# Attention layers of a decoder step: statistics combined behind the samples' keys, cache slots reordered, five tiles of o written early

### Which function is being tuned?

```python
def mixer_a(h, w_in, w_out, pos, bufs):
    qkv = (h @ w_in).reshape(B, T, N_GROUPS_A, 3, HG_A, HD_A)
    for g, (window, dil) in enumerate(A_GROUPS):   # (128,1) (512,4) (2048,16)
        q, k, v = rope(qkv[:, :, g, 0], pos), rope(qkv[:, :, g, 1], pos), qkv[:, :, g, 2]
        if bufs is None:
            o, lse = dilated_window_prompt(q, k, v, window, dil)
        else:
            o, lse, nbuf = dilated_window_sample(q, k, v, bufs[g], window, dil)
        ...
    wts = jax.nn.softmax(jnp.stack(lses, axis=2), axis=2)
    o = (jnp.stack(outs, axis=2) * wts[..., None]).reshape(B, T, A_OUT)
    return o.astype(h.dtype) @ w_out, new_bufs
```

### What does the change do?

The prompts' statistics of a group are written to memory and read back as soon as that group is done, so only the third group's remain after the ninth unit. VectorE takes `sample_mask(0)` to `(3)` and `weights(0)` ahead of its wait for them, and ScalarE's two exponentials for them move behind the last key copy. `turn_o` moves from between the keys to around the values and uses the two banks of `acc[:, 1]` in turn. The two slots outside `act_hi` now hold key units 2 and 3 instead of 0 and 1, and the other loads wait for `acc_ready` instead of `evac_done`. ScalarE writes the first five tiles of the prompts' high halves after the first batch's values, since the slots that lie over them are free by then.

```diff
                 s_kT = lsb("s_kT", [P, 4, PAIRS, 512])
                 s_mask = lsb("s_mask", [P, S_KEYS + 2 * NG * NS])
                 s_kv1 = lsb("s_kv1", [P, 4, 384])
-        s_kv = [work["s_kv0"][:, :, :], s_kv1[:, :, :]] + [work["s_kv"][:, j, :, :] for j in range(KV_SLOTS - KV_EARLY)]
+        s_kv = [work["s_kv"][:, j, :, :] for j in range(KV_SLOTS - KV_EARLY)]
+        s_kv[KV_EARLY:KV_EARLY] = [work["s_kv0"][:, :, :], s_kv1[:, :, :]]
+        OHI_EARLY = KV_EARLY * 4 * 384 // TOK
         a_zero, a_swapped, a_rope = sem("a_zero"), sem("a_swapped"), sem("a_rope")
         a_kT, a_vT, a_kcopy, a_vcopy = sem("a_kT"), sem("a_vT"), sem("a_kcopy"), sem("a_vcopy")
         a_kout, a_vout, a_nout = sem("a_kout"), sem("a_vout"), sem("a_nout")
...
                         else:
                             sp.dma_start(new_p[a, 0].rearrange("(i r) c h d -> i r c (h d)", r=QT)[:, :, c, hc], src[:, u % 2, :, :]).then_inc(out, 16)
 
+                def stats_out(g):
+                    sp.dma_start(scratch1[a].rearrange("(i r) c -> i r c", r=QT)[:, :, (g - 1) * 12:g * 12], a_st[:, g, :, :]).then_inc(a_bounce, 16)
+
+                def stats_back(g):
+                    sp.dma_start(a_stx1[:, :, (g - 1) * 12:g * 12],
+                                 scratch1[a].rearrange("(b p) c -> p b c", p=P)[:, :, (g - 1) * 12:g * 12]).then_inc(a_bounce, 16)
+
                 for u in range(NU + 1):
                     if u < NU:
                         for p in range(max(3, 3 * u + 2), 3 * u + 5):
                             sp_weights(sp, WeightTile("a_in", l, p))
+                    if u == PAIRS + 1:
+                        sp.wait_ge(a_probs, 18 * n + 6)
+                        sp.dma_start(scratch0[a].rearrange("(b p) c -> p b c", p=P), a_st[:, 0, :, :]).then_inc(a_bounce, 16)
+                    if u == PAIRS + 2:
+                        sp.wait_ge(a_bounce, 96 * n + 16)
+                        sp.dma_start(a_stx0[:, :, :], scratch0[a].rearrange("(i r) c -> i r c", r=QT)).then_inc(a_bounce, 16)
+                    if u == 2 * PAIRS + 1:
+                        sp.wait_ge(a_probs, 18 * n + 12)
+                        stats_out(1)
+                    if u == 2 * PAIRS + 2:
+                        sp.wait_ge(a_bounce, 96 * n + 48)
+                        stats_back(1)
                     if u == NU:
                         sp.wait_ge(a_probs, 18 * (n + 1))
-                        sp.dma_start(scratch0[a].rearrange("(b p) c -> p b c", p=P), a_st[:, 0, :, :]).then_inc(a_bounce, 16)
-                        for g in (1, 2):
-                            sp.dma_start(scratch1[a].rearrange("(i r) c -> i r c", r=QT)[:, :, (g - 1) * 12:g * 12], a_st[:, g, :, :]).then_inc(a_bounce, 16)
-                        sp.wait_ge(a_bounce, 80 * n + 48)
-                        sp.dma_start(a_stx0[:, :, :], scratch0[a].rearrange("(i r) c -> i r c", r=QT)).then_inc(a_bounce, 16)
-                        sp.dma_start(a_stx1[:, :, :], scratch1[a].rearrange("(b p) c -> p b c", p=P)).then_inc(a_bounce, 16)
+                        stats_out(2)
                     if u >= 1:
                         prompt_rows(u - 1)
                         if u % PAIRS == 0:
                             sample_rows(u // PAIRS - 1)
 
+                sp.wait_ge(a_bounce, 96 * n + 80)
+                stats_back(2)
                 for p in range(2, 10):
                     sp_weights(sp, WeightTile("a_out", l, p))
                 sp.wait_ge(a_vout, 16 * NU * (n + 1))
...
                 pool.wait_ge(evac_done, base["a_in", l] + A_TILES)
                 if l >= 3:
                     pool.wait_ge(c_stored, 16 * (2 + DEC_B))
-                for i, (kv, (g, batch, bs)) in enumerate(UNITS):
-                    if i == KV_EARLY:
-                        pool.wait_ge(evac_done, base["a_in", l] + NG * A_TILES)
+                for at in range(len(UNITS)):
+                    i = (2, 3, 0, 1)[at] if at < 4 else at
+                    kv, (g, batch, bs) = UNITS[i]
+                    if at == KV_EARLY:
+                        pool.wait_ge(acc_ready, base["a_in", l] + NG * A_TILES)
                     if KV_SLOTS <= i < 12 + KV_SLOTS:
                         pool.wait_ge(s_kTp, 3 * (12 * n + i - KV_SLOTS + 1))
                     elif i >= KV_SLOTS:
...
 
                 def turn_o(f):
                     pe.wait_ge(a_scaled, 3 * n + f // 3 + 1)
-                    if f >= 1:
-                        pe.wait_ge(a_turned, 9 * n + f)
+                    if f >= 2:
+                        pe.wait_ge(a_turned, 9 * n + f - 1)
                     for b in range(QT):
-                        last = nc.tensor.transpose(misc[0][:, b * P:(b + 1) * P], a_o[:, f // 3, b, (f % 3) * P:(f % 3 + 1) * P], ident[:, :])
+                        last = nc.tensor.transpose(acc[:, 1, f % 2, b * P:(b + 1) * P], a_o[:, f // 3, b, (f % 3) * P:(f % 3 + 1) * P], ident[:, :])
                     last.then_inc(a_oT, 1)
 
                 def turn_probs(batch):
...
                 sample_scores(K_STEPS[1])
                 turn_keys(6)
                 sample_scores(K_STEPS[2])
-                turn_o(0)
                 turn_keys(7)
-                turn_o(1)
                 sample_scores(K_STEPS[3])
                 turn_keys(8)
-                turn_o(2)
                 turn_keys(9)
-                turn_o(3)
                 turn_keys(10)
-                turn_o(4)
                 turn_keys(11)
-                turn_o(5)
                 sample_scores(K_STEPS[4])
-                turn_o(6)
-                turn_o(7)
                 sample_scores(K_STEPS[5])
-                turn_o(8)
                 turn_probs(0)
-                pe.wait_ge(a_turned, 9 * (n + 1))
+                pe.wait_ge(s_masked, 6 * (n + 1))
+                turn_o(0)
+                turn_o(1)
 
                 for i, (g, batch, bs) in enumerate(V_UNITS):
+                    if i == 5:
+                        turn_o(2)
                     if i == 6:
+                        turn_o(3)
+                        turn_o(4)
                         turn_probs(batch)
+                        for f in range(5, FT):
+                            turn_o(f)
+                        pe.wait_ge(a_turned, 9 * (n + 1))
                     if i % 6 == 0:
                         pe.wait_ge(s_masked, 6 * n + 5 + batch)
                     unit_wait(12 + i)
...
                             if i >= 4:
                                 act.wait_ge(s_unit, 24 * n + i - 3)
                             nc.scalar.activation(s_kT[:, i % 4, p, :], key_bank(i, p), ACT.Copy).then_inc(s_kTc, 1)
-                    if i == 4:
-                        combine_exp(0, 1, 0, QT * HG)
-                        combine_exp(1, 2, 0, QT * HG)
+                    if i == 11:
+                        combine_exp(1, 1, 0, QT * HG)
+                        combine_exp(2, 2, 0, QT * HG)
                     if i == 7:
-                        combine_exp(2, 0, 0, 1)
+                        combine_exp(0, 0, 0, 1)
                     if i >= 1 and last_of(i - 1):
                         sample_exp(NG * K_UNITS[i - 1][1] + K_UNITS[i - 1][0])
 
...
                     nc.scalar.activation(s_pt[0:NS, batch, 6:8, :], misc[2][0:NS, 2 * P:4 * P].rearrange("p (j n) -> p j n", n=P), ACT.Copy)
                     nc.scalar.activation(s_pt[0:NS, batch, 8, :], misc[3][0:NS, 0:P], ACT.Copy).then_inc(s_ptc, 1)
                 for i, (batch, g) in enumerate(S_ITEMS):
+                    if i == NG:
+                        for f in range(OHI_EARLY):
+                            act.wait_ge(a_turned, 9 * n + f + 1)
+                            nc.scalar.activation(prompt_cols(act_hi, f), turned(f), ACT.Copy).then_inc(a_ohi, 1)
                     done = max(j for j, u in enumerate(V_UNITS) if u[:2] == (g, batch)) + 1
                     act.wait_ge(s_unit, len(UNITS) * n + 12 + done)
                     nc.scalar.activation(s_kT[:, batch, g, 0:GW], sample_bank(batch, g)[:, 0:GW], ACT.Copy).then_inc(s_oc, 1)
...
                     for s in range(2):
                         nc.scalar.activation(sample_cols(act_hi, s, batch, g), sample_out(s, i), ACT.Copy).then_inc(s_hi, 1)
                 act.wait_ge(a_turned, 9 * (n + 1))
-                for f in range(FT):
+                for f in range(OHI_EARLY, FT):
                     nc.scalar.activation(prompt_cols(act_hi, f), turned(f), ACT.Copy).then_inc(a_ohi, 1)
                 for o in range(KD):
                     act_split(act, WeightTile("a_out", l, o + 2))
...
 
                 def turn_back(f):
                     dve.wait_ge(a_oT, 9 * n + f + 1)
-                    nc.vector.tensor_copy(turned(f), misc[0][:, :].rearrange("p (b i) -> p b i", i=P)).then_inc(a_turned, 1)
+                    nc.vector.tensor_copy(turned(f), acc[:, 1, f % 2, :].rearrange("p (b i) -> p b i", i=P)).then_inc(a_turned, 1)
 
                 def weights(batch):
```

(31 more changed lines are left out.)

### Where does the old version spend its time?

How to read it: one execution, slowest core, us unless ns; L and a number is a source line. 1 busy time by engine, 2 the same in 40 slices (tenths; PEclk the granted TensorE clock), 3 DMA queues, 4 the chain that set the end, 5 groups by cost and what they waited for, 6 DMA issues and landing times.

```text
span 3046.6 us, 55234 instructions
## 1 busy us (share of the span) xinstructions
PE 2877.8 (94%) x24167; PEld 2765.3 (91%) x24167; DVE 1386.7 (46%) x1865; ACT 959.3 (31%) x1669; POOL 613.6 (20%) x515
## 2 busy tenths in 40 slices
PE   7997899999999988988999999999999987999998
PEld 6996599999999887858999998999999974999998
DVE  4554443443577434344444354334465544433432
ACT  5553322222233423213222223222235544222222
POOL 0001141222310012103222144112230011412213
PEclk9998899999999988769999999999999997999999
DMA  4336333443332100213453341343333354344342
GB/s 118 88 85 175 120 97 120 126 127 119 104 81 77 50 2 2 57 55 94 127 160 120 119 126 60 120 132 121 119 120 90 85 162 129 96 126 126 120 126 97
DMA packets 440935, 318.38 MB, mean 105 GB/s; under 512 B 17053, under 2 KB 427342, under 8 KB 438359
## 3 DMA queue, kind: packets, MB, share of 16 engines
q1 hardware_dynamic: 430967, 277.10, 30.1%
q0 software_dynamic: 9728, 37.75, 4.0%
HBM read 299.52 MB, written 71.68 MB: 122 GB/s over the span
## 4 chain that ended last, share of the span: by engine, by line
PE 84%; DVE 6%; ACT 3%; DMA 3%; issue 2%; POOL 1%; SPq 1%; ACTq 0%; DVEq 0%; POOLq 0%
PE acc L233 69%; DMA scratch<-a_st 2%; PE misc L1762 1%; PE misc L943 1%; ACT a_sw L1152 1%; PE misc L889 1%; ACT a_p L1108 1%; PE misc L1773 1%; PE acc L1891 1%; PE acc L1082 1%; PE misc L1916 1%; PE acc L1832 1%; PE misc L1830 1%; PE misc L1777 1%; DVE a_t L1240 1%
## 5 line engine op out<-in xcount | busy, mean ns | idle before, releaser
L233 PE MATMUL acc<-act_hi,w_hi 128*128 128x272 f32 x3856 | 818.3, 294 | 24.3 <-DVE act_lo L283 14.0
L233 PE MATMUL acc<-act_hi,w_lo 128*128 128x272 f32 x3856 | 803.5, 290 | 0.0
L233 PE MATMUL acc<-act_lo,w_hi 128*128 128x272 f32 x3856 | 803.2, 290 | 0.0
L218 DVE TENSOR_TENSOR w_lo<-w_raw,w_hi 128x1024 fp32r<-128x1024 f32 (+1 forms) x367 | 585.9, 1596 | 309.4 <-ACT w_hi L211 307.8
L233 PEld LDWEIGHTS acc<-act_hi,w_hi 128*128 128x128 f32 x3856 | 608.9, 190 | 31.8 <-issue 23.7
L233 PEld LDWEIGHTS acc<-act_lo,w_hi 128*128 128x128 f32 x3856 | 610.7, 190 | 0.0
L233 PEld LDWEIGHTS acc<-act_hi,w_lo 128*128 128x128 f32 x3856 | 610.1, 190 | 0.0
L211 ACT ACTIVATE w_hi<-w_raw 128x1024 fp32r<-128x1024 f32 (+1 forms) x367 | 387.8, 1057 | 689.5 <-PE acc L233 628.7
L233 PE MATMUL acc<-h_hi,w_hi 128*128 128x272 f32 x2048 | 425.8, 289 | 0.0
L233 PE MATMUL acc<-h_lo,w_hi 128*128 128x272 f32 x2048 | 422.4, 287 | 0.0
L233 PE MATMUL acc<-h_hi,w_lo 128*128 128x272 f32 x2048 | 422.0, 287 | 0.0
(11 more groups left out here) (378 smaller groups left out, 2567.2 us busy)
## 6 DMA issues: line engine op xcount, KB each, us to landing
w_raw<-mlp_w SPq DMA_DIRECT2D x256, 512.0 KB, 3.9
new_a_kv_s<-cache_a_kv SPq DMA_DIRECT2D x128, 381.0 KB, 4.5
s_kv<-cache_a_kv POOLq DMA_DIRECT2D x40, 768.0 KB, 7.4
w_raw<-a_w_in SPq DMA_DIRECT2D x54, 512.0 KB, 4.0
w_raw<-b_w_in SPq DMA_DIRECT2D x32, 512.0 KB, 4.1
w_raw<-a_w_out SPq DMA_DIRECT2D x16, 576.0 KB, 4.0
s_kv<-cache_a_kv POOLq DMA_DIRECT2D x32, 192.0 KB, 7.9
new_a_kv_s<-cache_a_kv SPq DMA_DIRECT2D x16, 372.0 KB, 4.6
```

The costliest lines, as they stand in the source:

```text
L218: nc.vector.tensor_tensor(w_lo[:, t.slot, 0:t.kt, :], w_raw[:, t.raw, 0:t.kt, :], w_hi[:, t.slot, 0:t.kt, :].bitcast(F32), ALU.subtract).t ...
L233: last = nc.tensor.matmul(acc[:, t.first % 2, s, 0:HALF], w[:, t.slot, k, :], a[:, k, s * HALF:(s + 1) * HALF], start=(k == 0 and i == 0), ...
```

### How long did it take before?

| what | value |
|---|---|
| time, median of 3 runs | 3032.35 us (3027.4 to 3033.57) |
| the profiled execution | 3048.38 us, span 3046.6 us |
| TensorE matmul busy | 2877.8 us, 94% of the span |
| VectorE busy | 1386.7 us, 46% |
| ScalarE busy | 959.3 us, 31% |
| mean DMA rate | 105 GB/s |
| on the chain: TensorE, VectorE, ScalarE, DMA | 84%, 6%, 3%, 3% |
| on the chain: `scratch<-a_st` | 2% |
| granted TensorE clock, layer 3, 2515 to 2521 us | 0.50 |

### Did it help?

The edit saved 0.95% of the run time.

The changed kernel takes 3000.82 us (median of 4 runs, 2996.48 to 3008.8) against 3030.26 us before (4 runs as well): 29.4 us less, a ratio of 0.9905 with a 95% interval of 0.9883 to 0.9928.

The account below looks back on a forecast made before the run. It took a queue of dependencies on the statistics' way through memory as the bound; 16.7 and about 5 us saved, about 1.5 and 4 lost, about 1 regained: about 17 us a layer, 34 in all, 2998 us, between 2984 and 3016.

Parts of the forecast that it names:

- The stop in front of the keys, 16.7 us, is saved: Layers 0 and 3, seventh key unit: TensorE no longer stands still there for the statistics, saving 16.7 us in each layer.
- The loads can follow, and the keys stay bound by TensorE: Layer 3 keys: ten units left load by 2508 us at 273 GB/s; TensorE reaches the last at about 2518 us.
- Turns and scalings that leave the keys save 5 us: Among the samples' keys: turns of o and scalings no longer crowd between them, saving about 5 us a layer.
- The statistics are back before the last masks need them, so that nothing new waits: Behind the keys: the third group's statistics, one write in place of three, return by about 2515 us, before the last masks.
- About 4 us are lost to seven turns between the batches of values: Between the value batches: seven turns of at least 0.44 us, only partly hidden by a 6.72 us load wait, cost about 4 us.
- About 1.5 us are lost because key unit 0 is loaded late: Start of the keys: unit 0, no longer loaded early, takes some 6.7 us to land, costing about 1.5 us a layer.
- The early high halves give back 1 us: Ahead of the output tiles: high halves written early give back about 1 us a layer.

### Why the prediction came out right, and which of its steps missed

The main cause of the outcome is the order of the work. Before, VectorE and ScalarE waited for the prompts' statistics, whose last write to memory alone took 26.88 us in layer 0 and 25.73 us in layer 3, ahead of work that the samples' keys needed, and TensorE stood still for 18.2 and 16.7 us in front of the seventh key unit. With the statistics of all groups written only at the end again, as before the change, and all else of it kept, the kernel took 3002.97 us, a ratio of 0.9904 to before, against 0.9905 for the whole change. With the early writing alone, in the old order, it took 3027.91 us, a ratio of 0.9989 (0.9959 to 1.0019): no gain that the scatter of the runs lets one see. With the slots' new order and the early high halves undone it took 3002.65 us, a ratio of 0.9907. What is left as the cause is the new order on VectorE, ScalarE and TensorE; its three moves (masks and weights ahead of the wait, exponentials behind the last key copy, turns behind the keys) were not run apart.

The forecast was 17 us a layer and 2998 us; the traces show 17.6 us in layer 0 and 11.4 us in layer 3, and the time came to 3000.82 us. Point by point:

- **The stop in front of the keys, 16.7 us, is saved.** It held. From the second to the seventh key unit 28.90 us became 11.55 us in layer 0 (17.4 us less) and 27.36 became 12.74 us in layer 3 (14.6 us less).
- **The loads can follow, and the keys stay bound by TensorE.** The first half held: DMA ran at 292 GB/s from 2440 to 2470 us where it had run at 273 GB/s in the stretch with the stop, and none of TensorE's waits among the keys is for a load. The second half held only in part: TensorE waited 6.7 us in layer 0 and 6.4 us in layer 3 for ScalarE's copies of keys. The longest of these waits, 3.7 us, came with the new order: by the trace the copies stood on ScalarE behind an exponential that waited 3.35 us for the fourth mask, and that mask now stands on VectorE behind the first batch's weights.
- **Turns and scalings that leave the keys save 5 us.** They did leave the keys: from the seventh key unit to the transposes of the first probabilities 29.47 us became 21.48 us in layer 0 (8.0 us less) and 28.96 became 24.10 us in layer 3 (4.9 us less). But the next point takes this back.
- **The statistics are back before the last masks need them, so that nothing new waits.** They were back in time (297.73 us in layer 0, 2467.37 us in layer 3). What failed is the conclusion: the sum has no term for work that stands ahead of the values. Masks 4 and 5 now stand on VectorE behind the combination and two scalings, and the combination waits for exponentials that stand on ScalarE behind the copy of the last key unit, 11.09 us in layer 3. So the values wait: TensorE stood 7.8 and 5.1 us ahead of the first turn of o, and from the first transposes of the probabilities to the first values 2.90 us became 11.33 us in layer 0 and 3.46 became 9.05 us in layer 3, a loss of 8.4 and 5.6 us. (In layer 3 TensorE also paused for 2.0 us among the last scores, for a reason that the trace does not show; both figures of layer 3, this one and the 4.9 us above, would be larger without that.) Taken together, from the seventh key unit to the first values 32.37 us became 32.81 us and 32.42 became 33.15 us: the two scalings and the turns were moved, not hidden, and the 5 us never came. With the scalings cut to a 24th the values started 3.06 us earlier after the last key transpose in both layers, which shows that the scalings are on the path.
- **About 4 us are lost to seven turns between the batches of values.** This net loss did not come: from the first values to the first output tile 29.12 us became 28.47 us and 29.32 became 29.03 us. The turns did lengthen the gap between the two large groups of value matmuls, from 8.1 to 10.1 us in layer 0 and from 8.0 to 10.1 us in layer 3, so about half of the 4 us; the rest fell into the time in which the last loads were on their way. But the second group, which had run at a granted clock of 0.53 and 0.50 behind the gap, ran at 1.00 behind the turns, and took 2.72 us in both layers in place of 5.15 and 5.35 us.
- **About 1.5 us are lost because key unit 0 is loaded late.** This did not come. Its load is issued first and landed 4.9 us after it was issued in layer 3 (2439.15 to 2444.06); the first key transpose starts 5.74 and 5.30 us after the last input tile, against 5.77 us before.
- **The early high halves give back 1 us.** The way was right, the size too large: with slots and halves undone, the first output tile came 0.4 us later, by which its wait for the low halves had grown.

That the sum came out near is luck: the missed wait (about 7 us a layer) stood against two net losses that did not come (5.5 us) and a gain in the keys that was larger by 1.5 us (6.5 against 5 us on average). What the change gained in the end is the stop. The gain of layer 3 is 6.2 us smaller than that of layer 0, mostly in the keys: the stop that went had been 1.5 us shorter there, and its keys ran at a lower clock, with 11.03 us from the first key unit to the second in place of 7.76 us before, and 12.74 us from there to the seventh where layer 0 took 11.55 us.

Taking the new wait away does not pay by itself. With masks 4 and 5 ahead of the statistics the values started 8.3 us earlier after the last key transpose in layer 0, but the kernel took 2999.78 us: the combination, scalings and second weights then stood ahead of the second batch, which needs all nine turns, and TensorE waited 4.3 us there instead. With the scalings cut as well, the stretch from the first values to the first output tile fell from 36.29 to 30.29 us in layer 0 and from 37.57 to 33.96 us in layer 3, while the time fell only by 3.4 us, to 2996.37 us, which the scatter of the runs does not resolve. How much of VectorE's row another order could still hide was not tried; in layer 3 VectorE stood idle for 11.09 us ahead of it, waiting for an exponential whose inputs were ready.

### What carries over to other kernels?

When a slow round trip holds up an engine's list, look at what stands behind it in the same list and needs nothing from it: moving that ahead kept most of the gain here even with the trip as slow as before (3002.97 us against 3000.82 us, though the trace of one layer was 8 us worse for it), while shortening the trip alone brought nothing that the time could show (a ratio of 0.9989). Then follow the wait to its new place, on every engine of its chain, and put it into the sum: work that is moved from one engine's busy stretch to another's wait is not saved. Here the exponential stood behind a key copy on ScalarE, and the last masks behind the scalings on VectorE. Before paying for work put into a later stage, see whether that stage already waits there; seven turns between two batches of values lengthened the gap by 2 us, since part of it was a wait for loads, and the matmuls behind took 2.4 to 2.6 us less, at a higher clock.

### What did the runs show of the hardware that was not expected?

The matmuls behind a gap ran faster where work had been put into the gap. Here are the gap between the two large value groups and the second group of layer 0, the kernel before and then the one after (length us, busy time of TensorE, its weight loads, VectorE, ScalarE and GpSimd, the granted clock, the DMA share, GB/s).

```profile
339.00:347.00 8.00, 5.56 (x35) 1.94 (x37) 0.00 (x0) 2.89 (x8) 3.70 (x6) 0.87 0.82 243
347.00:352.00 5.00, 5.00 (x33) 1.46 (x32) 0.00 (x0) 0.00 (x0) 0.00 (x0) 0.53 0.40 86
```

```profile
323.00:333.00 10.00, 8.78 (x63) 5.08 (x59) 4.55 (x7) 5.72 (x13) 3.69 (x6) 1.00 0.80 234
333.00:336.00 3.00, 3.00 (x34) 1.21 (x34) 0.00 (x0) 0.64 (x3) 0.00 (x0) 1.00 0.07 14
```

Before, TensorE was busy for 5.56 of 8 us and the clock of the group behind was 0.53, near the lower of its two levels (1.2 GHz); after, it was busy for 8.78 of 10 us and the clock stayed at 1.00 (2.4 GHz). The group took 5.15 us before and 2.72 us after. Turns in the gap were not always enough: with masks 4 and 5 ahead of the statistics all nine turns stood ahead of the second group, and it took 2.8 us in layer 0 but 4.5 us in layer 3, at a granted clock of 0.57 (2531 to 2535 us), behind a stretch in which TensorE had been busy for 12.04 of 16 us.

The same first keys took 7.77 us from the first key unit to the second in some executions and 9.5 to 11.1 us in others, at a lower granted clock. Three stretches after the change follow, with the same columns: the first keys of layer 0, then two of layer 3.

```profile
264.00:270.00 6.00, 4.63 (x77) 3.89 (x76) 2.20 (x5) 1.38 (x4) 0.75 (x1) 1.00 1.03 256
...
2444.00:2450.00 6.00, 4.14 (x29) 3.63 (x29) 3.70 (x10) 3.24 (x13) 1.82 (x3) 0.85 1.03 315
2450.00:2456.00 6.00, 5.31 (x64) 4.64 (x64) 1.50 (x5) 0.60 (x1) 0.00 (x0) 0.50 1.04 334
```

In layer 3 the clock stood at 0.50, its lower level, from 2450 to 2456 us, behind a stretch in which TensorE was busy for 4.14 of 6 us; the prompt's last eight value matmuls took 1.97 us there and 1.10 us in layer 0. It came with the change and without it: the kernel with the early statistics alone took 11.0 us for these keys in both layers, the one with all statistics late 7.8 us in both. So, as far as these traces go, 3.3 us of a layer are decided by something that none of the changed parts sets. What sets it stays open.

A small transfer among large ones can take long. Reading back one group's statistics, 512 rows of 48 bytes (24 KB), took 18.6 us in layer 0 and 7.3 us in layer 3 while cache loads were under way, and 1.6 to 2.0 us before, when TensorE's stop had let the loads run dry.

```profile
DMA to landing us min/median/max: 3.7/5.1/18.6
```

This line is of the kernel after, over the six reads of the statistics in its two layers; the four beside the input tiles landed in 3.7 to 5.5 us.
